# Gated delta rule heads on one core: two products of z moved from behind level one of the triangular inverse to level five

**Trace summary.** The page is one execution under the profiler, slowest core; times in us unless marked ns, Lnnn a source line. Parts: engine busy times, 40 slices in busy tenths (PEclk is TensorE's granted clock), DMA queues, the critical chain, the costliest instruction groups (busy, mean ns, idle before and its releaser), DMA issues.

```text
span 1791.0 us, 36612 instructions
## 1 busy us (share of the span) xinstructions
PE 1641.7 (92%) x15043; PEld 1031.4 (58%) x15043; DVE 881.6 (49%) x1880; ACT 659.5 (37%) x1316; POOL 122.6 (7%) x308
## 2 busy tenths in 40 slices
PE   4999999999999989999999999999999979677888
PEld 2465465654654575858586868676754544333443
DVE  1362360631713465868777777777730552111163
ACT  2151440622511355555656564646510111111123
POOL 6000010000000000000000000000000012121200
PEclk9999999999989999999999999999999989999999
DMA  9330110301200221111112120201035479999841
GB/s 335 102 98 2 47 48 0 95 0 47 88 14 12 87 62 48 49 48 49 57 39 75 39 78 26 71 26 71 3 114 218 188 259 419 421 420 413 339 156 47
DMA packets 105445, 210.93 MB, mean 118 GB/s; under 512 B 10186, under 2 KB 78119, under 8 KB 92012
## 3 DMA queue, kind: packets, MB, share of 16 engines
q1 hardware_dynamic: 99256, 197.52, 30.6%
q0 software_dynamic: 4896, 8.40, 1.2%
q10 hardware_dynamic: 1172, 3.27, 0.5%
HBM read 203.80 MB, written 14.81 MB: 122 GB/s over the span
## 4 chain that ended last, share of the span: by engine, by line
PE 53%; DMA 10%; DVE 3%; ACT 2%; issue 1%; SPq 0%; DVEq 0%; ACTq 0%; POOL 0%; POOLq 0%
PE ps L1439 12%; DMA W<-in_moe_w_up_dram 10%; PE ps L1450 5%; PE ps L2462 5%; PE ps L1609 4%; PE ps L1578 4%; PE ps L3038 3%; PE ps L2852 3%; PE ps L496 2%; PE ps L1480 2%; PE ps L1461 1%; PE ps L1490 1%; PE ps L1502 1%; PE ps L1465 1%; PE ps L2865 1%
## 5 line engine op out<-in xcount | busy, mean ns | idle before, releaser
L1439 PE MATMUL ps<-hT,W 128*128 128x512 f32 x512 | 230.0, 594 | 2.2 <-ACTq L95 2.2
L1439 PEld LDWEIGHTS ps<-hT,W 128*128 128x128 f32 x512 | 95.0, 190 | 99.4 <-issue 97.3
L584 PE MATMUL ps<-hT,W 128*128 128x512 f32 x288 | 141.0, 612 | 4.2 <-DVE spare L189 4.2
L1450 PE MATMUL ps<-W,hT 128*128 128x256 f32 x512 | 126.0, 393 | 0.0
L1450 PEld LDWEIGHTS ps<-W,hT 128*128 128x128 f32 x512 | 94.5, 193 | 13.3
L2017 DVE SCALAR_TENSOR_TENSOR arena<-ps,arena 128x510 f32<-128x510 f32 (+1 forms) x128 | 95.4, 745 | 12.3 <-ACT arena L1737 8.9
L2462 PE MATMUL ps<-W,yT 128*128 128x512 f32 x216 | 93.1, 592 | 0.9 <-ACT yT L1831 0.9
L1841 ACT ACTIVATE W<-ps 128x512 f32<-128x512 f32 x96 | 57.5, 599 | 76.4 <-PE ps L1578 36.4
L1609 PE MATMUL ps<-W 64*64 64x64 f32 x2304 | 77.1, 220 | 0.0
L584 PEld LDWEIGHTS ps<-hT,W 128*128 128x128 f32 x288 | 49.4, 190 | 45.9 <-issue 44.2
L1578 PE MATMUL ps<-W,arena 64*64 64x64 f32 x2048 | 68.8, 221 | 7.6 <-DVE spare L189 6.9
(11 more groups left out here) (531 smaller groups left out, 2909.0 us busy)
## 6 DMA issues: line engine op xcount, KB each, us to landing
W<-in_w_in_dram SPq DMA_DIRECT2D x33, 512.0 KB, 6.6
W<-in_gdn_w_in_dram SPq DMA_DIRECT2D x16, 1024.0 KB, 7.6
arena<-in_moe_w_up_dram SPq DMA_DIRECT2D x16, 1024.0 KB, 6.0
arena<-in_moe_w_down_dram SPq DMA_DIRECT2D x16, 1024.0 KB, 10.0
W<-in_moe_w_up_dram SPq DMA_DIRECT2D x16, 1024.0 KB, 7.4
W<-in_moe_w_down_dram SPq DMA_DIRECT2D x16, 1024.0 KB, 5.8
W<-in_moe_w_gate_dram SPq DMA_DIRECT2D x16, 1024.0 KB, 6.6
arena<-in_moe_w_gate_dram SPq DMA_DIRECT2D x14, 1024.0 KB
```

What stands on the lines that cost most here:

```text
L584: mm = pe.matmul(ps[:, 5 + i % 2, :], w[:, k, j, :], hT[:, k, :], start=(k == 0), stop=(k == ND - 1))
L1439: mm = pe.matmul(ps[:, 6 + k0 % 2, :], wg[:, k, j * P:(j + 1) * P], hT[:, k, :], start=(k == 0), stop=(k == ND - 1))
L1450: mm = pe.matmul(ps[:, 4 if t < 2 else 1, 256 * (t % 2):256 * (t % 2) + 256], hT[:, k, t * P:(t + 1) * P], wz[:, k, :], start=(k == 0), st ...
```

**Old kernel.**

| what | value |
| --- | --- |
| median of 3 runs | 1795.11 us (1793.84 to 1795.57) |
| the profiled execution | 1792.81 us, span 1791.0 us, mean granted clock 0.983 |
| PE busy | 1641.7 us (92%), 15043 matmul records |
| DVE busy | 881.6 us (49%) |
| ACT busy | 659.5 us (37%) |
| products of z, L1450 | 512 records, 126.0 us busy, no idle time before them |

**Reference program.**

```python
def _gated_delta_rule(q, k, v, beta, g):
    """S_t = exp(g_t)(I - b_t k_t k_t^T) S_{t-1} + b_t k_t v_t^T ; o_t = S_t^T q_t."""
    ...
    kb = k * beta[..., None]
    lhs = eye + jnp.einsum("nbhik,nbhjk->nbhij", kb, k) * decay * (1.0 - eye)
    u = solve(lhs, v * beta[..., None])
    w = solve(lhs, kb * jnp.exp(gc)[..., None])
    ...

def _gdn_mixer(x, w_in, conv_w, a_log, dt_bias, norm_w, w_out):
    qkv, z, ab = jnp.split(x @ w_in, [GDN_CONV_CH, GDN_CONV_CH + GDN_VAL_WIDTH], axis=-1)
    ...
    o = _rms(o) * norm_w.astype(F32) * jax.nn.silu(
        z.astype(F32).reshape(bsz, seq, GDN_V_HEADS, GDN_HEAD_DIM))
    return o.reshape(bsz, seq, GDN_VAL_WIDTH).astype(x.dtype) @ w_out
```

**Patch.** Before, three products of quarter 2 follow `V 0` of level one and the other five stand at that level's end; products 0 and 1 of quarter 3 follow `V 0` of level five, 2 and 3 come ahead of its `T 1`, and the last four follow `V 1` of level six. After, three products stand at the end of level one; the last two of quarter 2 follow `V 0` of level five, and products 0 and 1 of quarter 3 follow its `V 1`, one step later. The rest keeps its place. No product is added or taken out.

```diff
@@ -1587,6 +1587,8 @@
                     if st == 0 and lv == 1:
                         z_part(s, 2, range(3))
                     if st == 0 and joined:
+                        z_part(s, 2, range(6, ND))
+                    if st == 1 and joined:
                         z_part(s, 3, range(2))
                     if st == 1 and top:
                         z_part(s, 3, range(4, ND))
@@ -1613,7 +1615,7 @@
                 if lv == 3:
                     k_tokens(s)
                 if lv == 1:
-                    z_part(s, 2, range(3, ND))
+                    z_part(s, 2, range(3, 6))
```

**After the run.** The edit hardly moved the run time (-0.28%).

The change made the kernel faster by 0.28%: median 1788.87 us (1785.95 to 1791.02, 12 runs) against 1793.65 us for the kernel before (12 runs), ratio 0.9972 with a 95% interval of 0.9963 to 0.9981, which is 3.4 to 6.6 us. The span of the profiled execution went from 1791.0 to 1787.4 us.

What follows compares the result with a forecast made beforehand. TensorE was taken to set the pace. Per turn, -0.2 us behind level one, +0.97 us of products and -0.97 us of hole gave -1.6 us over eight turns, or 1793.5 us, range 1788.5 to 1801.

Steps and rivals of the forecast that it cites:

- the hole is late instructions and shrinks by what is put ahead of it: End of level five: instructions arrive late, so 0.97 us of products put ahead shrink the hole from 1.37 to about 0.4 us.
- The strongest other side: End of level five: hole keeps its length, each turn pays 0.77 us, about 1801 us; slower by over 0.2% had chance 0.25.
- The win behind level one: Level two's second group starts at about 1004.0 instead of 1004.2: some 0.2 us won a turn, the rest becomes a wait.
- would hold level two back: Level two could begin at 1002.3 instead of 1003.25, but its second group needs the placement VectorE ends at 1003.70.
- the time from its end to the product that waits: Level two, second group: VectorE's placement ends at 1003.70, the group starts at about 1004.0.
- The sum: Per turn: -0.2 us behind level one, +0.97 us of products, -0.97 us of hole; -1.6 us over eight turns.
- The range: Whole kernel: time predicted to lie between 1788.5 and 1801 us, around 1793.5 us.
- the likeliest case: Whole kernel: time within 0.2% of the kernel before, chance 0.44.
- The case that I gave as the good one: End of level five: hole closes in full, level six follows at once; about 0.6 us a turn, 5 us in all, 1790 us.

**Why the prediction was right in its mechanism and small in its size.**

The main cause of the measured 4.8 us: 0.97 us of matmuls in each of eight turns moved from behind level one to level five, ahead of a hole: a place where TensorE stood still anyway, waiting for its next instruction block. In the kernel before it stood still there for 1.1 to 1.6 us in every turn, 11.2 us in all; in the changed kernel 2.0 us of it are left. About half of the gain, 0.3 us a turn or 2.4 us, is this directly. About as much again goes with a higher granted clock, a part that fits the numbers but was not shown alone. With the products taken from behind level one but put at the end of level three, where TensorE does not wait, six turns took 3.97 us more and the kernel was 0.22% slower; put into level five, six turns took 1.28 us less and it was 0.28% faster.

**That the hole is late instructions and shrinks by what is put ahead of it: right.** Level six begins 5.23 us after level five before the change and 5.29 us after it, with 0.97 us of products more between them, and the eight holes fell from 11.2 to 2.0 us. The forecast left 0.4 us of the one of 1.37 us; 0.14 us of it is left. Two products a turn added there that nobody reads, 7.8 us of work in all, cost about 2 us. In the kernel before, an instruction packet of 16 KB lands 1.3 to 1.5 us before each hole ends, and where the hole moved, the packet moved with it. With the two products more, four matmul records in each turn, the hole of the fifth turn stood 20 records earlier in the code, and when 128 empty instructions were put ahead of level one of the first turn, it left the end of level five and came up shorter in level six.

**The strongest other side, a hole that belongs to the switch from 32-row to 64-row products: wrong.** With the 128 empty instructions the switch is passed without a gap in most turns, 3.74 us after level five began.

**The win behind level one, forecast as 0.2 us a turn: right in kind, too small.** It was 0.36 us, 2.9 us over eight turns. That VectorE's second placement (its copy of the second group's T back into place) would hold level two back was right: it ended 8.40 us after level one's start before the change and 8.37 us after it. The step that failed was the time from its end to the product that waits: I took 0.3 us, and in the changed kernel it was 0.15 us (the copy ends at 1001.31 us, the product starts at 1001.46 us).

**The sum, forecast as -1.6 us: too small by 3 us.** The turns as such gave 0.36 us less 0.06 us, 0.3 us each, some 2.4 us over eight; six of them from start to start show 1.28 us against one trace of the kernel before and 1.78 us against another, which has a stretch at the half clock among them. What the sum did not have at all is the clock: this term failed by being left out. Behind a long hole in the last two turns the granted clock can fall to half (0.57 of full speed over 1284 to 1288 us before, 1.00 over 1280 to 1285 us after), and products that take 1.13 us take 1.81 us. Two traces of the kernel before had one and two such stretches there, the changed kernel none. It does not follow each time: in three traces with long holes 6 of 24 were followed by it, and one of 1.82 us was not. In the last turn it took 5.56 us from the start of level six to the end of its z products before (1282.68 to 1288.24 us) and 3.94 us after (1279.52 to 1283.46 us), so this stretch cost about 1.6 us; the two in the second trace of the kernel before cost 1.3 and 0.9 us. The other executions agree: the mean granted clock was 0.9820 over 54 of the kernel before and 0.9833 over 12 of the changed one, and 0.0013 of a span of 1791 us is, by estimate, 2.3 us of work at the full clock. Moving only the pairs of products in level five one step later, which splits the hole into a wait of 0.83 us and one of 0.49 us in the fifth turn, left the six turns as long as they were (520.61 against 520.29 us) and still made the kernel 0.15% faster (interval 0.03 to 0.27%). Its trace has no such stretch, and its 12 executions have a mean granted clock of 0.9839. With the products put at the end of level three, where the hole stays, it is 0.9818. That the clock brings the rest of the gain fits these numbers, but no run held the clock still to show it alone.

**The range held the time, 1788.87 us in 1788.5 to 1801, but only just, and the likeliest case did not come.** Within 0.2% had the most weight; it was 0.28%. Of the 4.6 us between the forecast of 1793.5 us and the time, 1.5 us come from the starting value, 1795.11 us over three executions against 1793.65 us over twelve. The case that I gave as the good one, 5 us won and 1790 us, needed level six to follow its last product at once. That is not how it came about: the hole is closed but for 0.1 to 0.6 us, yet the floor of 5.2 us from level five to level six stands. That the measured 4.8 us come near its 5 us is luck, since about half of them goes with the clock, which was not in it.

**Left open:** in the two traces of the kernel before, the clock is also at half at the start of the first turn (0.97 and 0.91 granted over 640 to 700 us, 1.00 in the changed kernel), behind a wait of 3.24 us on VectorE that both kernels have. The 0.91 holds a second stretch, at 674 us, right behind the hole of 1.88 us in that turn. The first turn takes 90.0 and 92.3 us there and 87.8 us in the changed kernel. The hole of level five can't be the cause of what comes ahead of it, and the trace of the kernel with its products in level three has the long hole and a granted clock of 1.00 over 640 to 700 us, though at half shortly ahead of that, from 634 to 638 us. I take the stretch at the start for chance in single traces, which is not shown. The mean granted clock of an execution does not say where it was lost, so how much of the gain in it comes from behind the holes stays open.

**What to carry to other kernels.**

A gap of TensorE that the profile puts down to "issue" behind a burst of very small products is worth a look at the instruction packets: if one lands 1.3 to 1.5 us before the gap ends, as it did here, work put between the start of the burst and the gap may be nearly free, up to the gap's length (7.8 us of it cost about 2 us here). Moving work there pays only by what its old place gives back, so read first which wait comes up behind it: here 0.97 us was taken away and 0.36 us came back. And look at the granted clock behind such a gap: closing it may return more than the gap, where the clock used to fall there.

**What the runs showed of the hardware.**

- A block of instructions took 0.9 to 1.4 us on its queue, and at the end of level five of the kernel before TensorE went on only 1.3 to 1.5 us after it had landed. Level five has 272 records of matmuls and weight loads in 3.8 us, and level six began 5.0 to 5.4 us after it did.
- The hole came at the same products in each turn because a turn holds almost exactly eight blocks: it crept from no record of level five left behind it in the second turn to three in the eighth. Four matmul records more in each turn moved it by four a turn, and 128 empty instructions moved it out of that place.
- An empty instruction with a semaphore increment is not free on TensorE's queue: 128 of them made a wait of 3.24 us one of 15.86 us, 0.10 to 0.12 us each.
- Of 24 holes of 1.1 to 1.9 us with short products around them, six of 1.5 to 1.9 us were followed by a stretch at the half clock, five of these in the last two turns. The stretches of the last two turns cost 0.9 to 1.6 us each. I had counted only the length of such holes.
